# Scan with chunked state: the output chunk's products placed behind the state's products, in the order u, v, state

## The diff under test

`carry_y` is called right behind `carry_state`, before the Z and FC products and not behind them; inside it the products with u come first, then v, then the state. The wait for the masked r, which group 7 had no need of, is now made in all groups.

```diff
@@ carry_y
                     for p in range(2):
                         pe.wait_ge(*done("u across", l, m, p))
-                    if m < 7:
-                        pe.wait_ge(*done("masked r", l, m + 1))
+                    pe.wait_ge(*done("masked r", l, min(m + 1, 7)))
                     def o(p, q):
                         return bank[1][rows(p), (2 + q) * P:(3 + q) * P]
                     for q in range(2):
                         for p in range(2):
-                            shared(o(p, q), state[rows(p), d, q, :], ar_of[d][rows(p), q, c, 1, :], q == 0, False)
+                            shared(o(p, q), uu[:, p, q, :], from_u[:, 2 * p + q, :], q == 0, False)
                     for q in range(2):
                         for p in range(2):
-                            shared(o(p, q), uu[:, p, q, :], from_u[:, 2 * p + q, :], False, False)
+                            shared(o(p, q), vrows(c, p, q), from_v[:, 2 * p + q, :], False, False)
                     for q in range(2):
                         for p in range(2):
-                            ins = shared(o(p, q), vrows(c, p, q), from_v[:, 2 * p + q, :], False, q == 1)
+                            ins = shared(o(p, q), state[rows(p), d, q, :], ar_of[d][rows(p), q, c, 1, :], False, q == 1)
@@ solve
                 if n:
                     carry_state(l, n - 1)
+                    carry_y(l, n - 1)
                 pe.wait_ge(*done("F4", l, n))
                 four(bank[5][:, 0:256], EC[:, 0], FG[:, 0])
                 four(bank[5][:, 256:512], FG[:, 0], EC[:, 0]).then_inc(*tick(products, "Z product", l, n))
                 pe.wait_ge(*done("masked k", l, n, 1))
                 across(bank[3], second, FG[:, 0], EC[:, 1], second).then_inc(*tick(products, "FC product", l, n))
-                if n:
-                    carry_y(l, n - 1)
                 pe.wait_ge(*done("Z", l, n))
                 pe.wait_ge(*done("masked r", l, n))
                 four(bank[0], DD[:, 0], DD[:, 1]).then_inc(*tick(products, "Z2 product", l, n))
```

## What the kernel has to compute

```python
def step(state, inp):
    r_t, w_t, k_t, v_t, a_t, b_t = inp
    sa = jnp.einsum('bhvk,bhk->bhv', state, a_t)
    state = (state * w_t[:, :, None, :] + sa[..., None] * b_t[:, :, None, :]
             + v_t[..., None] * k_t[:, :, None, :])
    return state, jnp.einsum('bhvk,bhk->bhv', state, r_t)
```

## Where the time went without the edit

| | |
|---|---|
| time, median of 3 runs | 2819.7 us (2817.42 to 2822.39) |
| profiled execution | 2818.58 us, its span 2816.6 us |
| TensorE matmul / weight load | busy 2725.1 us (97%) / 2257.2 us (80%) |
| VectorE / ScalarE | 1920.2 us (68%) / 1526.0 us (54%) |
| chain that ended last | PE 90%, DVE 6%, ACT 2%, issue 1% |
| its largest lines | PE bank L504 87%, PE bank L728 2% |
| layer 0's scan, 115 to 240 us | PE 118.91 of 125.00 us, DVE 91.32, ACT 47.78 |

### Its profile

How to read it: one execution, slowest core, us unless ns; L and a number is a source line. 1 busy time by engine, 2 the same in 40 slices (tenths; PEclk the granted TensorE clock), 3 DMA queues, 4 the chain that set the end, 5 groups by cost and what they waited for, 6 DMA issues and landing times.

```text
span 2816.6 us, 49651 instructions
## 1 busy us (share of the span) xinstructions
PE 2725.1 (97%) x19384; PEld 2257.2 (80%) x19384; DVE 1920.2 (68%) x2522; ACT 1526.0 (54%) x2048; POOL 0.2 (0%) x4
## 2 busy tenths in 40 slices
PE   7999999999999999899999989999999999999998
PEld 5787777887888888668778978888888888888886
DVE  3877574336322233677757579889898988889897
ACT  5534473223322222553446457777777777777775
POOL 0000000000000000000000000000000000000000
PEclk8999999999999999999999999999999999999999
DMA  6011372234222232201134449999999999999995
GB/s 275 2 48 46 118 264 99 90 105 158 80 100 92 103 121 104 75 1 48 46 135 156 181 184 355 350 345 365 353 360 357 356 349 346 363 353 360 358 356 222
DMA packets 79842, 575.91 MB, mean 204 GB/s; under 512 B 8768, under 2 KB 10176, under 8 KB 10176
## 3 DMA queue, kind: packets, MB, share of 16 engines
q1 hardware_dynamic: 78960, 568.49, 53.4%
q10 hardware_dynamic: 720, 5.09, 0.5%
HBM read 572.49 MB, written 1.05 MB: 204 GB/s over the span
## 4 chain that ended last, share of the span: by engine, by line
PE 90%; DVE 6%; ACT 2%; issue 1%; DMA 0%; SPq 0%; DVEq 0%; ACTq 0%
PE bank L504 87%; PE bank L728 2%; ACT arena L1445 1%; PE bank L1353 1%; PE bank L1149 1%; DVE arena L2351 1%; DVE weights_low L2039 1%; DVE hT L2028 0%; DMA xT<-xin 0%; ACT weights_high L1445 0%; PE bank L934 0%; DVE arena L2015 0%; DVE arena L2254 0%; DVE arena L2135 0%; ACT modT L1445 0%
## 5 line engine op out<-in xcount | busy, mean ns | idle before, releaser
L1445 ACT ACTIVATE weights_high<-ring 128x1024 fp32r<-128x1024 f32 (+1 forms) x366 | 508.9, 1398 | 294.8 <-PE bank L504 291.9
L1445 ACT ACTIVATE arena<-bank 128x256 f32<-128x256 f32 (+7 forms) x582 | 256.0, 455 | 744.4 <-PE bank L504 664.0
L2039 DVE TENSOR_TENSOR weights_low<-ring,weights_high 128x1024 fp32r<-128x1024 f32 x220 | 266.7, 1224 | 401.7 <-ACT weights_high L1445 401.5
L2540 DVE TENSOR_TENSOR weights_low<-ring,weights_high 128x2048 fp32r<-128x2048 f32 x146 | 334.4, 2290 | 65.3 <-ACT weights_high L1445 65.1
L504 PE MATMUL bank<-h_low,weights_high 128*128 128x512 f32 (+1 forms) x960 | 347.5, 362 | 0.0
L504 PE MATMUL bank<-arena 64*64 64x64 f32 (+4 forms) x4944 | 268.6, 243 | 18.2 <-DVE arena L2254 4.5
L504 PE MATMUL bank<-weights_high,tokens_high 128*128 128x512 f32 x684 | 271.9, 397 | 1.6 <-DVEq L2582 1.6
L504 PE MATMUL bank<-weights_high,tokens_low 128*128 128x512 f32 x684 | 267.1, 390 | 0.0
L2540 DVE TENSOR_TENSOR more_weights_low<-arena,weights_high 128x2048 fp32r<-128x2048 f32 x108 | 247.4, 2290 | 25.3 <-ACT weights_high L1445 25.2
L504 PEld LDWEIGHTS bank<-arena 64*64 64x64 f32 (+3 forms) x4944 | 225.7, 143 | 41.6 <-issue 16.8
L1445 ACT ACTIVATE weights_high<-arena 128x2048 fp32r<-128x2048 f32 x108 | 207.0, 1917 | 47.2 <-PE bank L504 47.2
(11 more groups left out here) (297 smaller groups left out, 5370.8 us busy)
## 6 DMA issues: line engine op xcount, KB each, us to landing
ring<-wstream SPq DMA_DIRECT2D x372, 1024.0 KB, 4.8
arena<-wstream SPq DMA_DIRECT2D x167, 1024.0 KB, 4.8
sm<-small ACTq DMA_DIRECT2D x2, 1568.0 KB, 10.5
xT<-xin SPq DMA_DIRECT2D x1, 2048.0 KB, 9.5
cn<-consts ACTq DMA_DIRECT2D x1, 1640.0 KB, 6.8
out<-hT SPq DMA_DIRECT2D x2, 512.0 KB, 3.0
router_w<-router ACTq DMA_DIRECT2D x1, 128.0 KB, 10.0
vec<-vecs SPq DMA_DIRECT2D x1, 121.5 KB, 2.4
```

Source lines behind the costliest of these rows:

```text
L1445: return nc.scalar.activation(o, i, func, **kw)
L2039: step(vx.tensor_tensor(ring_low[:, u % RING, cols], ring[:, u % RING, cols], wh[:, j % 4, :].bitcast(F32), ALU.subtract), "weights low", j)
L2540: return vx.tensor_tensor(low, raw, moe_high(q).bitcast(F32), ALU.subtract)
```

## Forecast, written ahead of the run

The scan was taken as bound by TensorE's own queue in program order. Ten steps with an output chunk at 0.25 us each add 2.5 us (0.09%), giving 2822 us, range 2817 to 2827.

## On the chip

About level: a run takes 0.19% more time than it did.

| | before | after |
|---|---|---|
| time, median of 16 runs each | 2820.36 us (2817.42 to 2826.86) | 2826.85 us (2822.25 to 2829.11) |
| ratio after / before | | 1.0019, 95% interval 1.0012 to 1.0026 |
| span of the profiled execution | 2816.6 us | 2822.7 us |

The kernel became slower by 0.19%, that is 0.0019 x 2820 = 5.4 us (3.4 to 7.3); the two medians lie 6.5 us apart.

The account below looks back on a forecast made before the run.

Parts of the forecast that it names:

- One pair of turns fewer: In each of ten steps with an output chunk, the new order saves one pair of 64-row/128-row operand changes: 0.17 to 0.34 us.
- Z2 0.2 to 0.35 us later: In the loop step, Z and its copy come later, so Z2, until now at 193.21, starts 0.2 to 0.35 us later.
- u0 0.2 to 0.4 us later: G1 and the state's update follow the later copy on VectorE with 0.33 us of slack, moving u0 by 0.2 to 0.4 us.
- the same delay and not a second one: u0's 0.2 to 0.4 us is Z2's delay passed on, not added; counted as 10 x 0.25 us.
- the 2.5 us forecast: Sum over ten steps with an output chunk, 10 x 0.25 us, 0.09%, inside the spread of the runs before.
- Within 0.2%: Whole kernel: time changes by no more than 0.2% either way, chance 0.92.
- the 2826 us that the prediction gave for a rival: No turn saved; copy, G1 and state run bare in ten steps, 0.6 us each; slower by over 0.2% had chance 0.06.
- That the output is ready earlier gains nothing for the state's update: On VectorE in the loop step, G1 stands before the state's update, so earlier output gains nothing.

## Afterwards

### Why the prediction was right in the place and mechanism, and short by half in the size

The main cause: the output products no longer stand over ScalarE's copy of Z. With their new place alone, the old order kept, the kernel was 0.30% slower than before (interval 0.18 to 0.42%), and with the new order at the old place it stayed where it was (ratio 1.0001, 0.9992 to 1.0010). At the old place 1.67 us of output products stood between FC and Z2 and ran while ScalarE copied Z. Moved ahead of Z they delay Z and cover nothing: Z2 waits 0.37 us for the copy, and G1, VectorE's first operation on that copy, and the state's update behind it end later, and so u0, the next step's first products with the new state, starts later. Putting just the four products with the state back behind FC ends that wait (2821.67 us; ratio 1.0007, 0.9998 to 1.0016) and, in the traces, brings seven of the ten steps that carry an output chunk to 0.19 to 0.22 us below the kernel before.

- **One pair of turns fewer, worth 0.17 to 0.34 us a step: right.** A turn is a change of the weight loads between 64-row and 128-row operands, and the turns ahead of u and of Z2 each showed 0.17 us of idle weight loading. With the order state, u, v at the new place an ordinary step is 0.30 us longer than with u, v, state. The Trainium skill, "TensorEngine Tiling (Array Packing)", section Key Properties, says that a change of tiling mode drains the engine; the trace agrees, with 0.17 us of idle weight loading at these changes.
- **Z2 0.2 to 0.35 us later, u0 0.2 to 0.4 us later: right for u0 in seven steps of ten, a little high for Z2.** Counted from the transposes of the step, Z2 came 0.15 us later (4.36 us behind them and not 4.21), and u0 0.22 to 0.25.
- **u0's delay as "the same delay and not a second one", times ten: the term that was mis-sized.** The sum took an ordinary step, 0.25 us, for all ten. In three of them (steps 2 and 3 of layer 0, step 3 of layer 1) VectorE makes a factor of 0.68 us for the second direction, placed between G1 and the state's update. Before, G1 ran early and this was hidden; now the factor hangs on the late copy as well, u0 waits 0.61 us for the state, and the step loses 0.83 us. With the factor ahead of G1 the same three steps lost 0.22 to 0.24 us, and the kernel took 2823.1 us against 2819.9 before (ratio 1.0008, 0.9999 to 1.0017). This adds 3 x 0.6 = 1.8 us to the 2.5 us forecast; the size rests on the traces, since the intervals of the two ratios overlap.
- **Left out: the groups behind the loop.** Their output products start 0.11 and 0.12 us later: with u first TensorE waits 0.57 us behind the last u and not 0.46. The ten steps and these two sum to 4.36 us, inside the interval of the measured loss (5.4 us, 3.4 to 7.3). What makes up the rest, if there is one, stays open.
- **The clock does not fill the gap in these traces.** In the profiled execution of the changed kernel the granted clock is 0.50 during the last output products of layer 0, 1.2 GHz in place of 2.4, and costs 1.35 us. The kernel before had such a stretch at the first products of the gates (428.30 to 431.71 us, clock 0.50), where the changed kernel kept 1.00 and won 1.55 us back.
- **Within 0.2%, and inside the range up to 2827 us: right, but narrowly.** The ratio of 0.19% has an interval that reaches 0.26%, and the median of 2826.85 us lies 0.15 us inside the range. It also lies next to the 2826 us that the prediction gave for a rival (no turn saved, ten steps at 0.6 us each); but a turn pair was saved, and the loss was 0.22 to 0.25 us in seven steps and 0.83 us in three.
- **That the output is ready earlier gains nothing for the state's update, since G1 stands before it: right for the time, but it kept the delay small.** VectorE's idle time in front of G1 rose from 3.4 us in three waits to 11.9 us in seven over layer 0's scan. But in the kernel before VectorE also stood idle for 0.88 us ahead of the update, which by the program waits for the output's products (the row below, from the step of layer 0 at 189 to 195 us), and in the changed kernel that wait is gone. So in this step G1 came 1.31 us later and the update's end only 0.47 us (with the 4.82 us between the two traces taken off).

```profile
193.41 0.28 DVE L2209 TENSOR_TENSOR state<-state,bank 64x128 f32<-64x128 f32 x1 [0.88 <-DVE scl L2202]
```

### What to carry to other kernels

Before a block of products is moved along an in-order queue, look at what it stands over: products that run while another engine copies a result fill what would be a wait, and once they are moved away the reader of the copy waits (here 0.37 us at Z2), even if the move saves turns. A forecast for a loop needs each kind of step: ask for every iteration what else the engine that is delayed has in program order between the delayed result and its reader. Where both gains are wanted, split the block: the part that shares its neighbours' shape can move, and a part as long as the copy stays. Here, by the traces, that turned a loss of 4.12 us over ten steps into a gain of 0.26 us; the time shows no gain over the kernel before (ratio 1.0007, 0.9998 to 1.0016).

### What the hardware showed that was not expected

In the profiled execution of the changed kernel TensorE's granted clock fell from 1.00 to 0.50, its lower level, for some 3 us at the end of layer 0's scan. In 2.00 us shortly before it fell, matmuls were busy for 1.33 us; at the like place the kernel before was busy for 1.27 of 2.00 us and kept 1.00, and fell to 0.50 some 190 us later, at the gates. The Trainium skill, "TensorE: Matmul & The Clock Gate", section What's actually happening, says that the gate has these two levels and that the engine's recent activity sets them; the two levels agree with the trace, and no run here shows why the clock fell at the end of one scan and not of the other.

The step that begins the second direction, step 4, holds a wait of TensorE for nothing that the profile shows, of changing length. In layer 1 it is 1.77 us in the kernel before and 2.9 us with the factor moved ahead of G1, and none of that kind stands at this place in the changed kernel; in layer 0 weight loading waits 0.79 us in the changed kernel, at a place where the kernel before has no such wait. It moves single traces by up to 2 us against the kernel before, so a change of this size is read from steps, not from spans. What it waits for stays open.
